# Low-rank up projections from rounded parts stacked to 128 rows in a hybrid block on 8 cores

## What was changed

`up0` and `up1` are computed from rounded parts. In iteration 0 they stay as they were; then ScalarE and VectorE split `lora` into a high and a low part, and GpSimd writes these to DRAM so that a decay stack and a rate stack arise, each with 64 rows of high parts over 64 rows of low parts. The decay stack is loaded once, the rate stack in each iteration from 1 to 7, since its home (row 4) holds transposed data at other times. The weights of a pair come as 128 rows by 256 columns (each 64 rows twice) on ScalarE's queue; ScalarE rounds them to `up_hi`, GpSimd makes `up_lo` for 64 rows. A part is then four products: for each stack one of 128 rows by `up_hi` and one of 64 rows by `up_lo`.

```diff
+        e.lora = [e.placed("lora_decay", [P, SEQ], memory_at, F32R), e.placed("lora_iclr", [P, SEQ], rows + 4 * SEQ * 4, F32R)]
+        e.lora_parts = [e.placed(n, [P, SEQ], rows + k * SEQ * 4, F32R) for k, n in enumerate(("lora_hi", "lora_lo"))]
+        e.up_raw = e.placed("up_raw", [P, 2 * P], rows + 3 * SEQ * 4)
+        e.up_hi, e.up_lo = (e.placed(n, [P, 2 * P], rows + 3 * SEQ * 4 + k * 2 * P * 4, F32R) for k, n in ((1, "up_hi"), (2, "up_lo")))
+        e.lora_d = nc.dram_tensor("lora_scratch", (2, P, SEQ), F32R, kind="Internal").ap()
...
-ACT_NEXT = {3: ["k"], 4: ["bias"], 5: ["up0"], ...
+ACT_NEXT = {1: ["up raw"], 3: ["k", "up hi"], 4: ["bias"], 5: ["up0"], ...
...
+        def keep_lora():
+
+            pool.wait_ge(lora_hi_made, 1)
+            pool.wait_ge(lora_lo_made, 1)
+            for n in range(2):
+                for k in range(2):
+                    pool.dma_start(e.lora_d[n][rows[k]], e.lora_parts[k][rows[n], :]).then_inc(lora_out, 16)
+
+        def load_lora(i):
+
+            if i == 1:
+                product_done(pool, "up1", 0)
+                pool.wait_ge(lora_out, 64)
+                pool.dma_start(e.lora[0][:], e.lora_d[0]).then_inc(decay_in, 16)
+            else:
+                product_done(pool, "QE", i - 1)
+                product_done(pool, "ownQ", i - 1)
+            pool.dma_start(e.lora[1][:], e.lora_d[1]).then_inc(iclr_in, 16)
+
...
+                if i == 0 and slot == 11:
+                    keep_lora()
+                if 1 <= i < PAIRS and slot == 0:
+                    load_lora(i)
+                if 1 <= i < PAIRS and slot == 4:
+                    pool.wait_ge(up_hi_made, i)
+                    tt(e.up_lo[0:N], e.up_raw[0:N], e.up_hi[0:N].bitcast(F32), ALU.subtract).then_inc(up_lo_made, 1)
...
-                pe.wait_ge(lup_in, 16 * (i + 1))
-                pe.wait_ge(tanh_made, 1)
-                for n in range(2):
-                    last = mm(banks[n], lup[rows[n], :], lora[rows[n], hs[part]], start=True, stop=True)
+                if i == 0:
+                    pe.wait_ge(lup_in, 16)
+                    pe.wait_ge(tanh_made, 1)
+                    for n in range(2):
+                        last = mm(banks[n], lup[rows[n], :], lora[rows[n], hs[part]], start=True, stop=True)
+                else:
+                    pe.wait_ge(up_lo_made, i)
+                    pe.wait_ge(decay_in, 16)
+                    pe.wait_ge(iclr_in, 16 * i)
+                    for n in range(2):
+                        mm(banks[n], e.up_hi[:, n * P:(n + 1) * P], e.lora[n][:, hs[part]], start=True, stop=False)
+                        last = mm(banks[n], e.up_lo[0:N, n * P:(n + 1) * P], e.lora[n][0:N, hs[part]], start=False, stop=True)
                 last.then_inc(done, 1)
...
+        def load_up(i):
+
+            if i > 1:
+                product_done(act, "H", i - 1)
+            act.dma_start(e.up_raw[:], d["lora_up2"][i]).then_inc(up_in, 16)
...
             elif name in ("pT0", "pT1"):
+                act.wait_ge(lora_out, 64)
                 filled_with(act, name, i)
...
+            elif name == "lora hi":
+                act.wait_ge(tanh_made, 1)
+                go(e.lora_parts[0][:], lora[:], ACT.Copy).then_inc(lora_hi_made, 1)
+            elif name == "up raw":
+                load_up(i)
+            elif name == "up hi":
+                act.wait_ge(up_in, 16 * i)
+                go(e.up_hi[:], e.up_raw[:], ACT.Copy).then_inc(up_hi_made, 1)
...
-                if part and i + 1 < PAIRS:
-                    load_lora_up(i + 1)
...
+            elif name == "lora lo":
+                vec.wait_ge(lora_hi_made, 1)
+                tt(e.lora_parts[1][:], lora[:], e.lora_parts[0][:].bitcast(F32), ALU.subtract).then_inc(lora_lo_made, 1)
```

More of the change, by code:

```diff
@@ L301, in hybrid_block @@
         e.sg = e.sb("gates", [P, 2, D])
-        e.mem_k, e.mem_v = (e.sb(n, [P, SEQ]) for n in ("mem_k", "mem_v"))
+        memory_at = e.arena("mem_k", SEQ)
+        e.mem_k = e.placed("mem_k_rows", [P, SEQ], memory_at)
+        e.mem_v = e.sb("mem_v", [P, SEQ])
         wide = e.arena("wide", 2 * KT * SEQ)
@@ L445 @@
 ACT_ATT = {1: ["exp0", "exp1"], 2: ["scale0", "scale1"], 3: ["avT"], 5: ["pT0"], 6: ["pT1"], 7: ["out"], 8: ["bon"]}
-ACT_NEXT = {3: ["k"], 4: ["bias"], 5: ["up0"], 6: ["up1", "sq"], 7: ["v"], 8: ["exps"], 9: ["root"], 11: ["ak"], 12: ["start", "r"], 13: ["am", "aq"], 15: ["split ak"], 17: ["av"]}
-ACT_FIRST = {**ACT_NEXT, 4: ["l0"], 5: [], 6: ["up0", "sq"], 7: ["up1", "v"], 8: [], 9: ["exps", "root"]}
+ACT_NEXT = {1: ["up raw"], 3: ["k", "up hi"], 4: ["bias"], 5: ["up0"], 6: ["up1", "sq"], 7: ["v"], 8: ["exps"], 9: ["root"], 11: ["ak"], 12: ["start", "r"], 13: ["am", "aq"], 15: ["split ak"], 17: ["av"]}
+ACT_FIRST = {**ACT_NEXT, 1: [], 3: ["k"], 4: ["l0"], 5: [], 10: ["lora hi"],  6: ["up0", "sq"], 7: ["up1", "v"], 8: [], 9: ["exps", "root"]}
 ACT_MEMORY = {0: ["load"], 2: ["squares"], 3: ["root_of_mean"], 4: ["ga"], 5: ["scaled"], 8: ["gb", "mT0", "mT1"], 9: ["l1"], 10: ["y square"], 11: ["l2"], 12: ["y root"], 13: ["gt"]}
@@ L452 @@
 VEC_NEXT = {4: ["shift k"],  6: ["scan0"], 7: ["scan1"], 8: ["shift v", "kk"]}
-VEC_FIRST = {**VEC_NEXT, 4: ["l0", "shift k"], 6: [], 7: ["scan0"], 8: ["scan1", "shift v", "kk"]}
+VEC_FIRST = {**VEC_NEXT, 4: ["l0", "shift k"], 6: [], 7: ["scan0"], 8: ["scan1", "shift v", "kk"], 10: ["lora lo"]}
 VEC_MEMORY = {3: ["mean"], 4: ["factor"], 8: ["mT0", "mT1"], 9: ["l1", "y sum", "y mean"], 11: ["l2"], 12: ["y var", "y ms"], 13: ["y rs"], 14: ["wbl"], 17: ["wbr"]}
@@ L552, in mix_phase @@
     om_made, scaled, tanh_made, sg_made = e.sem("om_made", "scaled", "tanh_made", "sg_made")
+    lora_hi_made, lora_lo_made, lora_out, decay_in, iclr_in, up_in, up_hi_made, up_lo_made = e.sem(
+        "lora_hi_made", "lora_lo_made", "lora_out", "decay_lora_in", "iclr_lora_in", "up_in", "up_hi_made", "up_lo_made")
     scanned, exps, sq_made, ln_made, root_made, am_made, products, dec_set = e.sem("scanned", "exps", "sq_made", "ln_made", "root_made", "am_made", "products", "dec_set")
@@ L1011, in split_after, with load_lora_up @@
             split(split_of(name, i) + SPLITS)
-        def load_lora_up(i):
-            act.dma_start(lup[:], d["lora_up"][i]).then_inc(lup_in, 16)
+        def load_lora_up():
+            act.dma_start(lup[:], d["lora_up"]).then_inc(lup_in, 16)
+        def load_up(i):
+            if i > 1:
+                product_done(act, "H", i - 1)
+            act.dma_start(e.up_raw[:], d["lora_up2"][i]).then_inc(up_in, 16)
         def load_start(i):
@@ L1206, in _ @@
         nc.scalar.preload_act_table_set(SIGMOID_SET)
-        load_lora_up(0)
+        load_lora_up()
         load_bias(0)
@@ L1990, in lay_out @@
     gate_up[0], gate_up[1, :32] = a["gate_up"][:P], a["gate_up"][P:]
-    lora_up = np.concatenate([a["decay_up"], a["iclr_up"]]).reshape(P, PAIRS, P).transpose(1, 0, 2)
+    lora_up = np.concatenate([a["decay_up"], a["iclr_up"]])[:, :P]
+    ups = np.concatenate([a["decay_up"].reshape(N, PAIRS, P), a["iclr_up"].reshape(N, PAIRS, P)], 2).transpose(1, 0, 2)
     sm = a["shift_mix"]
@@ L2002, in lay_out @@
         "mem": a["mem"], "wblocks": np.concatenate([pairs[:1], blocks_of(lora)[:1], pairs[1:], blocks_of(lora)[1:]]), "mix_units": np.concatenate(mix_units), "units": np.concatenate(units), "ffn_units": ffn_units,
-        "lora_up": lora_up, "gate_up2": gate_up.transpose(1, 0, 2), "params": par, "consts": constants(), "inv_start": inverse_start(), "rel_rev": a["rel_bias"][:, ::-1],
+        "lora_up": lora_up, "lora_up2": np.concatenate([ups, ups], 1), "gate_up2": gate_up.transpose(1, 0, 2), "params": par, "consts": constants(), "inv_start": inverse_start(), "rel_rev": a["rel_bias"][:, ::-1],
         "g_rows": np.stack([a["lnx_w"], a["lnx_b"], a["g_post_mix"], a["g_pre_cross"], a["g_post_cross"], a["g_pre_ffn"], a["g_post_ffn"]]),
```

## What the kernel has to compute

```python
z = p + (token_shift(p) - p) * shift_mix
r, k, v, zw, za, zg = jnp.split(z, [...], axis=-1)          # zw and za: 64 columns each
w_log = -jax.nn.softplus(-(decay_base + jnp.tanh(zw) @ decay_up)) - 0.5   # decay_up 64 x 1024
decay = jnp.exp(-jnp.exp(w_log.astype(f32)))
a = jax.nn.sigmoid(iclr_base + za @ iclr_up)                # iclr_up 64 x 1024, a is the rate
...
y = wkv7_scan(rh, heads(decay), kh, vh, kk, ah)             # 16 heads of 64
```

## The kernel as it stood

| what | value |
|---|---|
| time, median of 3 runs | 920.87 us (918.85 to 924.34) |
| span of the profiled core (core 2, the slowest) | 917.7 us |
| spans of the 8 cores | 907.5 to 917.7 us |
| TensorE busy | 845.4 us (92%) |
| VectorE busy | 590.3 us (64%) |
| ScalarE busy | 452.4 us (49%) |
| GpSimd busy | 118.1 us (13%), 55 instructions |
| 16 DMA engines, queue 1 | 103.69 MB, 35.1% of their time |

### One profiled run, no edit

How to read it: one execution, slowest core, us unless ns; L and a number is a source line. 1 busy time by engine, 2 the same in 40 slices (tenths; PEclk the granted TensorE clock), 3 DMA queues, 4 the chain that set the end, 5 groups by cost and what they waited for, 6 DMA issues and landing times. The chain is left out here.

```text
span 917.7 us, 20072 instructions; the slowest of 8 cores (907.5 to 917.7 us)
## 1 busy us (share of the span) xinstructions
PE 845.4 (92%) x8518; PEld 671.7 (73%) x8518; DVE 590.3 (64%) x1142; ACT 452.4 (49%) x670; POOL 118.1 (13%) x55
## 2 busy tenths in 40 slices
PE   2699999999999999999999999998878789799987
PEld 2478879769769769768868868845545767499965
DVE  2515687577577678578578578455644574388876
ACT  5435463454455346256356356343232365387764
POOL 0322312112111211311311311100410000000000
PEclk9799999999999999999999999999887788788878
DMA  8322222212112212212211210399624872389993
GB/s 255 126 70 85 88 66 88 69 42 87 64 55 82 77 55 82 77 55 81 76 57 59 71 53 26 108 321 310 186 68 148 250 218 76 126 259 320 333 324 110
DMA packets 38232, 117.04 MB, mean 128 GB/s; under 512 B 4064, under 2 KB 5232, under 8 KB 38144
## 3 DMA queue, kind: packets, MB, share of 16 engines
q1 hardware_dynamic: 32368, 103.69, 35.1%
q10 hardware_dynamic: 5776, 12.07, 4.2%
HBM read 115.17 MB, written 5.82 MB: 132 GB/s over the span
## 5 line engine op out<-in xcount | busy, mean ns | idle before, releaser
L750 PE MATMUL banks<-act_hi,w_hi 128*128 128x512 f32 (+1 forms) x528 | 204.6, 388 | 7.3 <-PEq L344 6.8
L752 PE MATMUL banks<-act_hi,w_lo 128*128 128x512 f32 (+1 forms) x528 | 187.3, 355 | 0.0
L751 PE MATMUL banks<-act_lo,w_hi 128*128 128x512 f32 (+1 forms) x528 | 186.6, 353 | 0.0
L200 DVE TENSOR_TENSOR unit_lo<-ring,unit_hi 128x704 fp32r<-128x704 f32 (+1 forms) x114 | 116.5, 1037 | 44.3 <-ACT unit_hi L192 42.5
L192 ACT ACTIVATE unit_hi<-ring 128x704 fp32r<-128x704 f32 (+1 forms) x114 | 103.0, 910 | 65.4 <-PE banks L212 48.4
L687 POOL TENSOR_TENSOR w_lo<-w_raw,w_hi 128x1024 fp32r<-128x1024 f32 x31 | 74.5, 2402 | 428.9 <-ACT w_hi L1007 428.9
L750 PEld LDWEIGHTS banks<-act_hi,w_hi 128*128 128x128 f32 x528 | 99.7, 189 | 36.6 <-issue 16.0
L752 PEld LDWEIGHTS banks<-act_hi,w_lo 128*128 128x128 f32 x528 | 99.7, 189 | 11.9
L751 PEld LDWEIGHTS banks<-act_lo,w_hi 128*128 128x128 f32 x528 | 100.1, 190 | 9.9 <-issue 1.9
L1379 DVE TENSOR_TENSOR lane_products<-a_lanes,inverse_lanes 128x126 f32<-128x126 f32 (+22 forms) x248 | 80.3, 324 | 5.4
L1258 DVE SCALAR_TENSOR_TENSOR state<-banks,chunk_decay,chunk_add 128x64 f32<-128x64 f32 x112 | 31.7, 283 | 70.5 <-PE banks L779 70.5
(11 more groups left out here) (294 smaller groups left out, 1541.1 us busy)
## 6 DMA issues: line engine op xcount, KB each, us to landing
ring<-in_units SPq DMA_DIRECT2D x54, 512.0 KB, 6.6
w_raw<-in_wblocks SPq DMA_DIRECT2D x51, 512.0 KB, 3.7
ring<-in_ffn_units SPq DMA_DIRECT2D x64, 352.0 KB, 6.6
ring<-in_mix_units SPq DMA_DIRECT2D x14, 512.0 KB, 10.8
bias_scratch<-ext_scratch SPq DMA_DIRECT2D x8, 640.0 KB
bias<-bias_scratch ACTq DMA_DIRECT2D x8, 640.0 KB, 4.0
x_tok<-in_x_win SPq DMA_DIRECT2D x8, 512.0 KB, 10.8
b_ring<-in_mix_units SPq DMA_DIRECT2D x8, 512.0 KB, 12.5
```

The lines of the kernel that those rows point to most:

```text
L200: e.nc.vector.tensor_tensor(e.u_wlo[k % SPLIT_RING][:, part], e.ring[:, u % RING, part], e.u_whi[k % SPLIT_RING][:, part].bitcast(F32), AL ...
L750: mm(to, whi[:, s, kt], e.hi[:, kt, cols], start=kt == 0, stop=False)
L751: mm(to, whi[:, s, kt], e.lo[:, kt, cols], start=False, stop=False)
L752: last = mm(to, wlo[:, s, kt], e.hi[:, kt, cols], start=False, stop=kt == KT - 1)
```

## Expected

The prediction took TensorE to bound the kernel where the change acts; -1.8 us for products and +2.4 us for waits summed to about +0.6 us, giving 921.3 us, range 917.5 to 925.5.

## Measured

The kernel now needs 1.4% more time.

The kernel became slower by 1.4%: it took 932.0 and 935.6 us against 918.9 to 924.3 us before, ratio 1.0137 (95% interval 1.0106 to 1.0168). The time lies above the predicted range.

A forecast was written before the change was run, and what follows sets the result against it.

The forecast's parts named there:

- TensorE as the bound: Whole iteration: TensorE busy 68.4 of 69 us, largest wait 3.5 us over all, so only its time or waits move the end.
- The sum for the products: Each of 14 parts: four rounded products take 1.26 us instead of 1.39, saving 0.13 us each, 1.8 us in all.
- a cost of going from plain to rounded products: Each part: 0.34 us for the first rounded product after plain ones, against 0.23 us between rounded 512-column products.
- The wait for up_lo: Part start in 7 iterations: TensorE waits 0.2 to 0.5 us for GpSimd's up_lo, 1.5 to 3.5 us in all.
- The moves and the reload by GpSimd: Iteration 0's extra splitting and the 0.5 MB reload per iteration fall in idle time; GpSimd worked 12.4 of 69 us.
- The strongest way to the other side: GpSimd's DMA issue or VectorE contention delays up_lo or state steps about 1 us per iteration: 927 us; slower by over 0.5%: 0.18.
- Its sum of +0.6 us: Whole kernel: -1.8 us for products plus 2.4 us for waits, about +0.6 us.

## Looking back

### Why the prediction was wrong, and what the time went into

**Main cause.** The changed kernel is 1.4% slower because each part alternates products of 128 and of 64 rows, four changes of height in each of 14 parts. At every change TensorE's next weight load does not run ahead, and the change costs about 0.2 us. With the low-part product widened to 128 rows and nothing else altered, the kernel took 920.0 us, ratio 0.9989 (0.9952 to 1.0026) to the kernel before; its stretch from the first product of a part to the second product behind it took 1.23 us against 2.02 us. That is about 0.79 us x 14 = 11 us, about the size of the whole slowdown.

All stretches below are from one profiled execution of each kernel, on core 6. The iterations are compared by the time from GpSimd's first attention mask to its last, a stretch that holds iterations 1 to 7 with all 14 parts: 486.1 us before, 497.3 us after.

**TensorE as the bound: right.** The prediction read that TensorE was busy 68.4 of 69 us in an iteration and that only its time or its waits could move the end. The gains and losses found are of these two kinds, and a lower clock behind the longest wait; taking them away shortened the stretch between the masks by what they add up to, within 0.6 us.

**The sum for the products: the step that failed.** The prediction counted the part with the first projection product behind it as 0.34 + 4 x 0.23 = 1.26 us, a gain of 0.13 us per part. The 0.23 us is the spacing of rounded 512-column products in the large projections, where 128-row products stand among 128-row products only. The new ones stood 0.40, 0.43, 0.43 and 0.42 us apart. The estimate was accurate for products of one height (1.23 us when all had 128 rows) and wrong for the diff, which has `e.up_lo[0:N]` in every second product: the changes of height were a term that it put at nothing. The trace of before already held the warning: the first projection product behind the plain 64-row products was followed at 0.34 us, not 0.23, and I carried this over as a cost of going from plain to rounded products. The 64-row state steps among the projections show the same on both sides (core 6 before: 0.33 us from the product at 467.18 to the step at 467.51, 0.34 us from the product behind it at 467.77 to the next at 468.11). Grouping the products of equal height, which leaves two changes, gave 1.64 us and 926.0 us, ratio 1.0056 (1.0004 to 1.0107): it is the changes that cost, not the number of 64-row products.

The Trainium skill has a rule that fits: "TensorEngine Tiling (Array Packing)", Key Properties, says that changing the tiling mode, as opposed to the tile, drains TensorE. If a 64-row product counts as another mode than a 128-row one, the traces agree: the loader sits idle 0.24 us at each change of height in the changed part, and load and product start together. That it is a drain is an inference; the traces show only the missing head start. The Trainium skill's "TensorE: Matmul & The Clock Gate", in the section on LDWEIGHTS, says that a load takes as long for few rows as for 128; here it took 183 ns for 64 rows and 188 ns for 128, so the small height saved next to nothing.

The 64-row products of the kernel before paid for changes of height too (two in a part), but used the array well in between: the upper and the lower rows were occupied at the same time, by two independent products, which start 0.01 us apart where the old products are put back amid the added work. Measured from the transposes ahead of it, a part was 2.09 us before, 2.54 us after, and 1.75 us with 128 rows throughout. The prediction started its count at the first product of the part and so left out that the old products also start later behind the transposes, 0.70 us against 0.52 us for rounded ones of 128 rows: with one height throughout, the gain is 0.34 us per part and not 0.13.

**The wait for up_lo: right in kind and size, but not in iteration 1.** The prediction gave 0.2 to 0.5 us for each of 7 iterations; six of them showed 0.29 us. Its terms were rougher than that: up_lo took GpSimd 0.73 us where 0.6 was put, and 470.98 + 0.6 is 471.58, not the 471.65 that stands there. It overlooked that iteration 1 lacks the state steps (`seq`) of later iterations, so TensorE arrives earlier and waited 1.3 us. With up_hi and up_lo made earlier the waits went and the stretch between the masks shrank from 497.3 to 492.4 us, while 6.3 us over the kernel before remained. So waits and the lower clock behind them came to 4.9 us on that core, and 6.3 us was due to the products alone.

**The moves and the reload by GpSimd: right.** They were forecast to fall into idle time. With the old products put back amid all the added work, the stretch from first to last mask grew by 2.5 us, 1.3 us of it in iteration 1 with its wait, and the kernel took 917.8 us, ratio 0.9966 (0.9925 to 1.0008). The strongest way to the other side named by the prediction, GpSimd's transfers or its contention with VectorE holding up every iteration by about 1 us, was therefore not the cause either: that direction was foreseen, its reason was not.

**The account.** Of the 11.2 us more between the first mask and the last on core 6, 6.3 us are products (14 x 0.45), 1.7 us six waits (6 x 0.29), 1.3 us the wait in iteration 1, and about 1.8 us the lower clock behind that wait (read from three cores of the same execution whose clock stayed up), together 11.1 us. The prediction had -1.8 us for products and +2.4 us for waits: it missed the products by 8.1 us, the waits by 0.6 us, and had no term for the clock. Its sum of +0.6 us would give 921.5 us; the 921.3 us forecast is a slip of no weight. The time of the kernel grew by 12.6 us; the last 1.4 us lie outside the stretch between the masks, where the tails of the cores of one execution differ by up to 15 us, and stay unassigned.

### What to carry to other kernels

On a saturated TensorE, cost a new product by its neighbours: take its spacing only from rows where the product before and the one behind have the same row count as in the new order. If a contraction is shorter than its neighbours, pad it to their height (1.23 us for the stretch here, against 2.02), or place products of equal height together (1.64 us). Running two short ones side by side on different rows was seen here with plain float32 products only. A lone short product in a stream of tall ones was the dearest form: 0.43 us to the next product where 0.23 is the rule. A helper result that TensorE waits for should be timed in the shortest iteration, not in a typical one.

### What the runs showed of the hardware that was not expected

- A change of height costs 0.2 us in two halves of 0.1 us, one on the spacing ahead of the first product of the new height and one behind it. Stretches with 0, 2 and 4 changes took 1.23, 1.64 and 2.02 us.
- 128 rows of low parts cost GpSimd no more than 64: 733 ns against 729 ns for 256 columns.
- The clock fell in iteration 1 on five of eight cores of the changed kernel and on three with products of equal height grouped, behind a 1.3 us wait and a part with changes of height; on core 6 of the changed kernel the granted clock was 0.81 and 0.92 in the two windows around and behind that part (115 to 120 and 120 to 130 us), and 512-column products stood 0.43 us apart, the lower of the two levels (1.2 GHz). With the same wait but 128-row products throughout, with the same wait and the old plain products, or with all changes of height but no wait, no core's clock fell. One trace of each is too little to tell whether that is the density of the work or chance.
